# Six of eight output tiles of a convolution module multiplied in plain fp32 from unsplit weights

## Chip, cores and metric

One Trainium2 chip, all 8 cores, one launch. Each core computes 128 of the 1024 tokens. The time is device microseconds of the slowest core; the span is from the first to the last instruction of a core in the profiled execution.

## The reference

Two layers of a decoder trunk. Layer 0 is a mixer (gMLP and sparse attention) and a SwiGLU feed-forward; layer 1 is a Conformer convolution module and a feed-forward. Each sub-layer is followed by `x = layer_norm(ALPHA * x + y)`. What matters here is layer 1 (D_MODEL 1024, FFN_HIDDEN 2816):

```python
def conv_module(x, w_in, b_in, dw_w, dw_b, ln_g, ln_b, w_out, b_out):
    C = w_out.shape[0]
    h = x @ w_in + b_in
    h = h[..., :C] * jax.nn.sigmoid(h[..., C:])
    h = lax.conv_general_dilated(h, dw_w[:, None, :], window_strides=(1,),
                                 padding=[(CONV_WIDTH - 1, 0)],
                                 dimension_numbers=('NWC', 'WIO', 'NWC'),
                                 feature_group_count=C) + dw_b
    h = jax.nn.silu(layer_norm(h, ln_g, ln_b))
    return h @ w_out + b_out
...
        x = layer_norm(ALPHA * x + y, norm_mix_g[layer], norm_mix_b[layer])
        f = swiglu(x, ffn_w_gate[layer], ffn_w_up[layer], ffn_w_down[layer])
        x = layer_norm(ALPHA * x + f, norm_ffn_g[layer], norm_ffn_b[layer])
```

## The kernel before

Features lie on partitions in 8 tiles of 128, tokens in the free dimension (128 of the core, and 32 more of its left neighbour until the convolution has used them). Products keep fp32 precision by splitting. A weight chunk of 128x1024 (512 KB) is loaded raw, ScalarE casts it to fp32r (its high part, L389), and VectorE subtracts that from the raw one and writes the rest as bf16 (its low part, L398). The left side (activations) is held as high and low fp32r halves next to each other, and as bf16. `linear` (L607) multiplies an output tile in two passes: for each of 8 k tiles an fp32r matmul of the high weights with both halves (256 columns, L629), then for each a bf16 matmul of the low weights (128 columns, L636). The two halves of the sum stand in one bank, and VectorE adds them later.

All weights come as one stream in the order of their use, planned in `plan_stream` (L104): nine raw buffers (four `w_raw`, five `late_raw`), seven pairs of split buffers (`w_hi`/`w_lo`, one of them late). A raw buffer is free again when its low part has been written, a split buffer when the output tile that uses it is complete. SyncE issues the loads in order (L442, the DMA is L449) and waits for each raw buffer. How far ScalarE and VectorE split ahead is written out: `BEHIND` for the norms, `linear_ahead` (planned with `PACE`) for the output tiles and the gate stage, `conv_ahead` for the convolution; `upto(n, engine)` splits all chunks up to number n at that place of the engine's program, and waits there for what it needs.

The stages of layer 1, with the program's names:

- Convolution. For each of 8 channel tiles TensorE makes the gate and value products, ScalarE the sigmoid, VectorE the sums of halves (L1290) and the GLU (L1539); 15 to 24 of the 31 taps are plain fp32 matmuls with diagonal weights on TensorE (`taps`, L828: 19 taps for tiles 5 and 6, 24 for tile 7), the others are VectorE instructions (L1512 to L1519), and L1528 adds the two. `taps(c)` waits for the GLU of tile c, which VectorE computes in the middle of its taps of tile c-1. After each tile VectorE splits up to `conv_ahead(c, 4)`: two chunks a tile; those of tiles 4, 5 and 6 are conv_out 0 to 5.
- Norm 2, of the convolution's output. TensorE sums over features with a matrix of 1/1024 (L780, L789 to L795) and keeps busy with 128x128 filler matmuls (L505); VectorE subtracts the mean (L1441) and scales (L1446); ScalarE applies the affine part and Silu twice per tile, once into fp32r (L1162), once in place (L1163, semaphore `ln_y`); VectorE makes the low half (L1452, `ln_lo`).
- conv_out, the 1024x1024 output product. `outputs` on TensorE multiplies the first six tiles at once, k by k as the norm's tiles arrive (each step waits for `ln_lo`), then calls `norm_shift(3)` (L772), which waits until VectorE has finished tile 0, then conv_out 6 and 7 and the sums of the next norm, with fillers between them. VectorE per tile: one addition with the second half of the bank (L1483; L1480 for tile 0), one with the first half and the bias (L1485), the next tile's residual term (L1494), the running sum of squares (L1431), and a split where `linear_ahead` says so. ScalarE per tile: a cast where it says so, and the square of the tile before (L1143), in that order.
- Norm 3, as norm 2 but with the identity in place of Silu; ScalarE casts two more chunks before the first normalised tile, and VectorE writes four low parts after the last.
- Gate stage: 22 pairs of gate and up tiles, the first six tiles at once, as in conv_out. VectorE adds the halves of a pair (L1566), ScalarE applies Silu (L1216). Then down1 and norm 4.

Chunks after conv_out are called gate 0, up 0, gate 1, up 1 and so on here.

## Time and profile before

| | |
|---|---|
| median of 2 runs | 579.57 us (579.50 to 579.63) |
| profiled execution, its own time | 578.07 us |
| its span (slowest core; others from 573.4) | 575.6 us |
| granted TensorE clock, mean of the span | 0.97 of full speed |
| busy: TensorE matmul / VectorE / ScalarE | 518.3 / 445.5 / 370.9 us |
| DMA | 109.61 MB, mean 190 GB/s |

The engines are PE (TensorE matmul), PEld (its weight load, beside PE), DVE (VectorE), ACT (ScalarE), POOL (GpSimd) and SP (SyncE; SPq is its DMA queue). L is a line of the kernel. "Issue" in the chain of waits is time in which the engine waited for nothing that the profile shows. A plain fp32 matmul has two records (x2) in the trace. The granted clock 1.00 is 2.4 GHz and 0.50 is 1.2 GHz. All rows are of core 5, unless a line says another. conv_out begins at 434 us, the gate stage at 460, down1 at 527.

### The profile page before, as it was taken

Reading aid. Unit: us, or ns where it says so; the run is one execution under the profiler, and the core shown is the slowest. Engines: PE = TensorE matmul, PEld = TensorE weight load, DVE = VectorE, ACT = ScalarE, POOL = GpSimd, SP = SyncE. Lnnn points to the kernel's source line nnn. Section 1 sums busy time; section 2 is a strip of 40 time slices with the busy share of each in tenths; the row PEclk is TensorE's granted clock in tenths of the full one; section 3 lists DMA queues with packets and bytes.
Section 4 is the critical chain, followed back from the end, with each engine's and each line's share of the span. In section 5 each row is a group of like instructions: output and inputs, shape, how many; then the busy total and the mean of one; then the engine's idle time right before and its main releaser. Section 6 shows DMA issues by size and latency. Waiting matters only on the chain.

```text
span 575.6 us, 11689 instructions; the slowest of 8 cores (573.4 to 575.6 us)
## 1 busy us (share of the span) xinstructions
PE 518.3 (90%) x4446; PEld 456.3 (79%) x4446; DVE 445.5 (77%) x897; ACT 370.9 (64%) x699; POOL 60.2 (10%) x120
## 2 busy tenths in 40 slices
PE   5899999968898998999998998899779799997994
PEld 4557898756575787999998997799778689997994
DVE  2653513567788569899997897899987989999696
ACT  3443324477876757798886857734437779897773
POOL 5210000151000030200007301002001000000000
PEclk7799999999898999999999999999999899999898
DMA  7990447589122049599998696352441559999961
GB/s 202 245 292 14 141 103 135 149 148 221 59 73 74 2 137 332 162 300 332 329 310 248 194 323 226 110 172 86 147 147 38 147 163 317 328 335 307 322 208 36
DMA packets 39843, 109.61 MB, mean 190 GB/s; under 512 B 3667, under 2 KB 14803, under 8 KB 39619
## 3 DMA queue, kind: packets, MB, share of 16 engines
q1 hardware_dynamic: 39040, 106.41, 61.5%
q0 software_dynamic: 640, 2.09, 1.4%
q8 instruction: 35, 0.57, 0.4%
q10 hardware_dynamic: 108, 0.38, 0.3%
q14 instruction: 20, 0.16, 0.1%
HBM read 108.26 MB, written 0.60 MB: 189 GB/s over the span
## 4 chain that ended last, share of the span: by engine, by line
PE 56%; DVE 24%; issue 9%; ACT 6%; DMA 3%; SPq 0%; POOL 0%; DVEq 0%; ACTq 0%
PE ps L629 20%; PE ps L636 9%; DVE w_lo L398 8%; PE ps L537 5%; PE ps L563 4%; PE ps L742 3%; ACT w_hi L389 3%; PE ps L828 3%; PE ps L545 2%; PE ps L728 2%; PE ps L569 2%; DMA w_raw<-in_x_t 2%; DMA w_raw<-in_weights 2%; PE ps L780 1%; PE ps L587 1%
## 5 line engine op out<-in xcount | busy, mean ns | idle before, releaser
L398 DVE TENSOR_TENSOR w_lo<-w_raw,w_hi 128x1024 bf16<-128x1024 f32 x81 | 99.0, 1238 | 18.9 <-ACT w_hi L389 18.5
L398 DVE TENSOR_TENSOR w_lo<-late_raw,w_hi 128x1024 bf16<-128x1024 f32 x75 | 90.7, 1221 | 4.8 <-ACT w_hi L389 4.6
L389 ACT CAST w_hi<-w_raw 128x1024 fp32r<-128x1024 f32 (+1 forms) x85 | 86.4, 1035 | 11.6 <-DMA w_raw<-in_weights 8.1
L629 PE MATMUL ps<-act_r,w_hi 128*128 128x320 f32 (+1 forms) x480 | 85.3, 318 | 3.4 <-DVE q_f L1292 2.3
L389 ACT CAST w_hi<-late_raw 128x1024 fp32r<-128x1024 f32 x75 | 77.3, 1040 | 4.4 <-PE ps L636 3.7
L629 PEld LDWEIGHTS ps<-act_r,w_hi 128*128 128x128 f32 (+1 forms) x480 | 71.0, 187 | 4.5 <-DVE q_f L1292 2.7
L629 PE MATMUL ps<-act_r_m,w_hi 128*128 128x256 f32 x352 | 53.8, 294 | 3.0 <-DVE act_r_m L1452 2.1
L629 PE MATMUL ps<-h_r,w_hi 128*128 128x320 f32 (+1 forms) x304 | 48.3, 311 | 5.6 <-ACT w_hi L389 5.0
L629 PEld LDWEIGHTS ps<-h_r,w_hi 128*128 128x128 f32 x304 | 43.9, 200 | 6.9 <-ACT w_hi L389 5.9
L629 PEld LDWEIGHTS ps<-act_r_m,w_hi 128*128 128x128 f32 x352 | 46.5, 193 | 3.5 <-issue 2.4
L636 PE MATMUL ps<-act_b,w_lo 128*128 128x160 bf16 (+1 forms) x480 | 42.4, 234 | 2.7 <-DVE w_lo L398 2.7
L1665 POOL TENSOR_SCALAR_AFFINE_SELECT diag<-cols 128x512 f32<-128x512 f32 (+1 forms) x36 | 27.2, 793 | 162.3 <-PE ps L636 70.7
L537 PE MATMUL ps<-x_r,w_hi 128*128 128x512 f32 (+1 forms) x128 | 34.5, 426 | 4.8 <-DVE x_r L395 2.7
L636 PEld LDWEIGHTS ps<-act_b,w_lo 128*128 128x128 bf16 (+1 forms) x480 | 32.0, 98 | 8.4 <-DVE w_lo L398 3.2
L828 PE MATMUL ps<-conv_x,diag 128*128 128x128 f32 x274 | 32.3, 276 | 6.5 <-issue 6.5
L537 PEld LDWEIGHTS ps<-x_r,w_hi 128*128 128x128 f32 x128 | 26.0, 212 | 14.3 <-DVE x_r L395 6.6
L828 PEld LDWEIGHTS ps<-conv_x,diag 128*128 128x128 f32 x274 | 31.2, 192 | 7.1 <-issue 7.0
L742 PE MATMUL ps<-probs_t,v_sel_win 128*64 128x128 f32 x256 | 24.4, 298 | 5.1 <-ACT probs_t L1083 3.1
L505 PE MATMUL ps<-ident_b 128*128 128x128 bf16 x272 | 21.1, 232 | 8.0 <-DVE rstd L1454 2.3
L728 PE MATMUL ps<-ident,probs 128*128 128x128 f32 (+1 forms) x138 | 24.9, 300 | 2.3 <-DVE probs L1343 2.1
L636 PE MATMUL ps<-act_b_m,w_lo 128*128 128x128 bf16 x352 | 26.5, 220 | 0.2 <-DVE w_lo L398 0.2
L505 PEld LDWEIGHTS ps<-ident_b 128*128 128x128 bf16 x272 | 18.2, 105 | 10.1 <-DVE rstd L1454 3.0
(244 smaller groups left out, 1006.5 us busy)
## 6 DMA issues: line engine op xcount, KB each, us to landing
w_raw<-in_weights SPq DMA_DIRECT2D x94, 512.0 KB, 6.7
late_raw<-in_weights SPq DMA_DIRECT2D x88, 512.0 KB, 7.4
w_raw<-in_x_t SPq DMA_DIRECT2D x8, 512.0 KB, 6.2
nbias<-bias_scratch SPq DMA_DIRECT2D x6, 512.0 KB, 12.6
w<-in_w SPq DMA_DIRECT2D x1, 1024.0 KB, 9.7
nbias_late<-bias_scratch SPq DMA_DIRECT2D x2, 512.0 KB, 16.9
nbias<-bias_scratch SPq DMA_DIRECT2D x8, 112.0 KB, 10.1
res<-in_x_own POOLq DMA_DIRECT2D x1, 640.0 KB, 9.1
```

Source lines behind the costliest of these rows:

```text
L389: nc.scalar.copy(out, raw).then_inc(hi_done, 1)
L398: e.tensor_tensor(lo_part(c, 0, c.cols), raw, hi_part(c, 0, c.cols), ALU.subtract).then_inc(c.lo[0], 1)
L505: nc.tensor.matmul(ps[:, b, 0:P], ident_b[:], ident_b[:], start=True, stop=True)
L537: nc.tensor.matmul(ps[:, banks[h], 0:n], hi_part(c, k * P, (k + 1) * P), x_r[:, x, k, t0 + h * n:t0 + (h + 1) * n], start=(k == 0 and x == ...
L545: last = nc.tensor.matmul(ps[:, banks[h], 0:n], lo_part(c, k * P, (k + 1) * P), x_b[:, k, t0 + h * n:t0 + (h + 1) * n], start=False, stop= ...
L563: nc.tensor.matmul(out, x_r[:, x, k, t * P:(t + 1) * P], hi_part(c, *cut), start=(k == 0 and x == 0), stop=False)
L629: nc.tensor.matmul(ps[0:m, b, 0:2 * t], hi_part(c, o_, o_ + m), x(k)[0], start=(k == 0), stop=False)
L636: last = nc.tensor.matmul(ps[0:m, b, 0:t], lo_part(c, o_, o_ + m), x(k)[1], start=False, stop=(k == tiles - 1))
L728: last = nc.tensor.transpose(ps[0:w, b, j * P:(j + 1) * P], probs[:, u % 2, c0:c0 + w], ident[:])
L742: last = nc.tensor.matmul(ps[at % 2 * DH:(at % 2 + 1) * DH, b, 0:P], v, probs_t[0:w, gi % 3, j * P:(j + 1) * P], start=(at < 2), stop=(at ...
L828: last = nc.tensor.matmul(taps_sum(c), diag[c][:, j, :], conv_x[:, c, CONV_W - 1 - j:CONV_W - 1 - j + TM], start=(j == 0), stop=(j == PE_T ...
L1665: last = nc.gpsimd.affine_select(out=diag[c][:, at:at + n, :], in_=cols[:, t0:t0 + n].unsqueeze(2).broadcast_to([P, n, P]), compare_op=ALU ...
```

## The change

The first six conv_out tiles are multiplied in plain fp32 straight from the raw weights (`raw_part`) and the normed activations in place (`norm_tile`), in two groups of three (`whole`), k by k; each step waits only for `ln_y`. Between the groups stands `norm_shift(3)`. Their chunks are never cast nor split and take no split buffer; their raw buffers are free when the tile is complete. Conv_out 6 and 7 stay as they were, now one after the other, and the filler matmuls of this `outputs` are gone. VectorE adds such a tile from one bank half: L1483 goes for tiles 1 to 5, and tile 0 keeps two instructions. ScalarE still writes the fp32r copy of each normed tile, VectorE its low half and GpSimd its bf16 copy, for tiles 6 and 7.

The places of the other splits move. ScalarE casts conv_out 6, 7 and gate 0 after channel tiles 5, 6 and 7 of the convolution (one each, before: two each of conv_out 0 to 5). VectorE splits nothing after tiles 4 to 7, writes the low parts of conv_out 6, 7 and gate 0 in a row after norm 2, then one chunk each before conv_out tiles 3, 4 and 5 (up 0, gate 1, up 1), gate 2 after the tiles, and up 2 and gate 3 after norm 3. ScalarE goes two chunks further: gate 2 at tile 6 and up 2 at tile 7, none before the first tile of norm 3. From the gate stage on the plan is the old one.

```diff
@@ plan
+WHOLE_OUT = 6
+WHOLE = [("conv_out", m) for m in range(WHOLE_OUT)]
@@ plan_stream
+        c.number, c.slot_free, c.lo_engine = n, None, None
+        if item in WHOLE:
+            last_raw[c.raw] = (sems["lin_full"], STEP[item] + 1)
+            chunks[item] = c
+            continue
@@ splitter
         def split(c, eng):
+            if c.item in WHOLE:
+                return
@@ how far ahead
-    BEHIND = {0: ("gate0", 0), 1: ("conv_gate", 0), 2: ("conv_out", 0), 3: ("gate1", 0)}
+    BEHIND = {0: ("gate0", 0), 1: ("conv_gate", 0), 2: ("conv_out", WHOLE_OUT), 3: ("gate1", 0)}
+    m_ahead = (2, 2, 2, 3, 4, 5, 6, 7)
...
+        while name != "w_out" and paced < len(ordered) and ordered[int(paced) - 1].item in WHOLE:
+            paced += 1
+        paced = min(free, paced)
+        if name == "conv_out":
+            paced = min(free, after(("conv_out", WHOLE_OUT), m_ahead[i]))
...
     def conv_ahead(c, pairs):
-        return after(CONV_ITEMS[min(2 * (c + pairs) + 1, 2 * KT + AT_ONCE - 1 + LATE_SLOTS - 1)])
+        if 2 * (c + pairs) + 1 < 2 * KT:
+            return after(CONV_ITEMS[2 * (c + pairs) + 1])
+        return after(CONV_ITEMS[2 * KT - 1]) if pairs > 3 else after(("conv_out", WHOLE_OUT), min(c + pairs - KT, 2))
@@ tensor_program
+        def whole(*items):
+            for item in items:
+                bank(lin_bank[item], (sum_done, STEP[item] + 1))
+            for k in range(KT):
+                pe.wait_ge(ln_y, WHOLE_NORM[items[0][0]] * KT + k + 1)
+                for item in items:
+                    c, x = chunks[item], norm_tile(WHOLE_NORM[item[0]], k)
+                    if k == 0:
+                        pe.wait_ge(*c.landed)
+                    last = nc.tensor.matmul(ps[:, lin_bank[item], 0:TM], raw_part(c)[:, k * P:(k + 1) * P], x,
+                                            start=(k == 0), stop=(k == KT - 1))
+                    if k == KT - 1:
+                        last.then_inc(lin_full, 1)
@@ ready, ready_b
-            if i:
+            if i != (WHOLE_OUT if name == "conv_out" else 0):
                 return
@@ order on TensorE
-                outputs("conv_out", 3, first=AT_ONCE)
+                whole(*(("conv_out", m) for m in range(WHOLE_OUT // 2)))
+                norm_shift(3)
+                whole(*(("conv_out", m) for m in range(WHOLE_OUT // 2, WHOLE_OUT)))
+                for m in range(WHOLE_OUT, KT):
+                    linear(("conv_out", m))
+                    for k in range(0 if m == WHOLE_OUT else m - 2, m - 1):
+                        norm_share(3, k)
+                norm_share(3, KT - 2)
+                norm_squares(3)
@@ norm(e), ScalarE; the last edit also on VectorE
-            if e < 4:
+            if e < 4 and e != 2:
                 upto(after(BEHIND[e], AT_ONCE - 1), act)
...
-                upto(after(BEHIND[e], AT_ONCE - 1 + LATE_SLOTS), act)
+                upto(after(BEHIND[e], 2 if e == 2 else AT_ONCE - 1 + LATE_SLOTS), act)
@@ outputs, VectorE
+                in_one = (name, m) in WHOLE
                 if m == 0:
+                    other = got if in_one else other
                     dve_wait(nc.vector.scalar_tensor_tensor(out=x, in0=x, scalar=ALPHA, in1=other, op0=ALU.mult, op1=ALU.add))
                 else:
                     dve.wait_ge(ln_pre, (KT - 1) * NORM_PARAM[e] + m)
-                    dve_wait(nc.vector.tensor_tensor(x, x, other, ALU.add))
-                if name == "conv_out":
+                    if not in_one:
+                        dve_wait(nc.vector.tensor_tensor(x, x, other, ALU.add))
+                if m == 0 and in_one:
+                    ins = nc.vector.tensor_scalar(x, x, col("conv_b_out", m), None, ALU.add)
+                elif name == "conv_out":
                     ins = nc.vector.scalar_tensor_tensor(out=x, in0=got, scalar=col("conv_b_out", m), in1=x,
                                                          op0=ALU.add, op1=ALU.add)
```

## Rows read from the trace of the kernel before

**Rows 1.** Busy time of each engine in a stretch, then clock, DMA share, GB/s

```profile
410.00:430.00 20.00, 14.72 (x130) 14.57 (x131) 17.38 (x50) 5.16 (x10) 0.00 (x0) 0.91 0.51 158
...
500.00:530.00 30.00, 27.97 (x293) 26.10 (x292) 30.00 (x46) 27.17 (x51) 0.00 (x0) 1.00 1.00 324
```

**Rows 2.** The chain of waits, 409 to 441 us: start, length, what

```profile
409.59 3.37 issue
412.97 4.48 PE ps L828 x38
...
419.99 7.22 PE ps L828 x48
...
434.48 6.18 PE ps L629 x48
```

**Rows 3.** Timeline of VectorE, 408 to 440 us: start, length, instruction

```profile
408.97 2.35 DVE L398 TENSOR_TENSOR w_lo<-late_raw,w_hi 128x1024 bf16<-128x1024 f32 x2
411.24 0.29 DVE L1431 TENSOR_TENSOR sq_sum<-sq_sum,square 128x128 f32<-128x128 f32 x1
...
412.49 0.38 DVE L1539 SCALAR_TENSOR_TENSOR conv_x<-sum_f,cols,silu_f 128x160 f32<-128x160 f32 x1
...
427.32 0.29 DVE L1528 TENSOR_TENSOR conv_y<-conv_y,ps 128x128 f32<-128x128 f32 x1
...
439.23 0.40 DVE L1452 TENSOR_TENSOR act_r_m<-conv_y,act_r_m 128x128 fp32r<-128x128 f32 x1 [0.37 <-ACT conv_y L1163]
```

**Rows 4.** Busy time by stretch again, core 5 at 422 and core 0 at 450

```profile
422.00:423.00 1.00, 1.00 (x7) 1.00 (x6) 0.94 (x3) 0.31 (x1) 0.00 (x0) 0.50 0.10 41
...
450.00:451.00 1.00, 1.00 (x8) 1.00 (x7) 0.96 (x4) 0.12 (x2) 0.00 (x0) 0.50 0.74 270
```

**Rows 5.** Timeline of TensorE, two split tiles of the gate stage

```profile
469.83 1.21 PE L629 MATMUL ps<-act_r_m,w_hi 128*128 128x256 f32 x8 [0.85 <-DVE sum_f L1566]
...
471.32 1.19 PE L629 MATMUL ps<-act_r_m,w_hi 128*128 128x256 f32 x8
```

**Rows 6.** Timeline of ScalarE, 438 to 459 us

```profile
438.64 0.48 ACT L1163 ACTIVATE conv_y<-conv_y,cols 128x128 f32<-128x128 f32 x1
...
456.25 1.03 ACT L389 CAST w_hi<-late_raw 128x1024 fp32r<-128x1024 f32 x1
...
458.13 0.49 ACT L1162 ACTIVATE act_r_m<-res,cols 128x128 fp32r<-128x128 f32 x1
```

**Rows 7.** Timeline of VectorE, 449 to 470 us

```profile
449.82 0.28 DVE L1483 TENSOR_TENSOR res<-res,ps 128x128 f32<-128x128 f32 x1
...
450.80 1.22 DVE L398 TENSOR_TENSOR late_lo<-late_raw,late_hi 128x1024 bf16<-128x1024 f32 x1
...
454.22 0.35 DVE L1485 SCALAR_TENSOR_TENSOR res<-ps,cols,res 128x128 f32<-128x128 f32 x1
...
464.83 2.35 DVE L398 TENSOR_TENSOR w_lo<-late_raw,w_hi 128x1024 bf16<-128x1024 f32 x2
...
469.37 0.41 DVE L1566 TENSOR_TENSOR sum_f<-ps,half 128x256 f32<-128x256 f32 x1
```

**Rows 8.** DMA issues at 423.80, 424.93, 518.79, 551.08: last column us to landing

```profile
w_raw<-in_weights SPq DMA_DIRECT2D x1, 512.0 KB, 3.5
...
w_raw<-in_weights SPq DMA_DIRECT2D x1, 512.0 KB, 5.6
...
late_raw<-in_weights SPq DMA_DIRECT2D x1, 512.0 KB, 10.3
...
late_raw<-in_weights SPq DMA_DIRECT2D x1, 512.0 KB, 6.2
```

**Rows 9.** Timeline of SyncE's DMA queue, the last two of these issues

```profile
518.79 0.33 SPq L449 DMA_DIRECT2D late_raw<-in_weights  x1
...
551.08 0.33 SPq L449 DMA_DIRECT2D late_raw<-in_weights  x1
```

**Rows 10.** Timeline of ScalarE, the cast of the chunk issued at 518.79

```profile
530.00 1.04 ACT L389 CAST w_hi<-late_raw 128x1024 fp32r<-128x1024 f32 x1
```

5 lines of the change are left out of this document (3 added, 2 removed).

## Prediction

> **What bounds the kernel now.** The profiled execution spans 575.6 us on the slowest of eight nearly equal cores, inside its own time of 578.07 us. I read the busy time by stretch first: from 410 to 430 us (the end of the convolution and the start of its norm) VectorE works 17.38 us of 20, and in the last feed-forward (500 to 530 us) all 30.00 of 30 [rows 1]. So a VectorE instruction taken out of either stage should be worth its length, unless another engine stands right behind. The chain of waits shows who does [rows 2]: before the tap sums of conv tile 6 TensorE has "issue" 3.37 us, and it starts them at 412.97, just as VectorE's GLU of that tile ends (412.49 + 0.38) [rows 3]; the 48 tap records of tile 7 end at 427.21, and the last addition of VectorE starts at 427.32 [rows 2, 3]. There both engines arrive together. After the norm, conv_out's first six tiles need 6.18 us for their fp32r half (48 records, paced by the norm's tiles) and then the bf16 half. What comes after conv_out is again a chain through VectorE and ScalarE until the gate stage runs in its rhythm.
>
> **Part 1, six splits leave the convolution.** ScalarE's cast is off the path there. VectorE's subtraction is on it: after tiles 4, 5 and 6 it makes two each, and two cost 2.27 us (408.97 to the next start at 411.24) [rows 3]. With all six gone VectorE would be 6.8 us early. TensorE is the limit now: the GLU of tile 6 moves up by 2.27 to end at 410.6, its 38 records take 4.48 (0.118 each) and end at 415.2; the GLU of tile 7 moves up by 4.54 and ends at 415.35; 48 records at 0.118 are 5.7 and end at 421.1 instead of 427.2. That is 6.1 less. In this trace those 48 took 7.22, since the granted clock was 0.50 in the middle of them, after the engine had stood idle for 3.37 us before tile 6 and had only one norm matmul from 417.45 to 419.99 before tile 7 [rows 2, 4]; the first gap shrinks to 1.1 and the second goes, so I take full clock. With the old 7.22 the gain is 4.5. Bounds: -6.1 and -4.5; value -6.1.
>
> **Part 2, conv_out.** Plain fp32 isn't new to the trace: a tap is the same matmul, 128x128 on 128 columns, in two records of 0.118, so 0.236. A tile of eight is 1.89 us. A split tile takes 1.49 (one started at 469.83, the next at 471.32) [rows 5]. Six tiles cost TensorE 2.4 more. The first three hide entirely: per norm tile they need 0.71 us and ScalarE delivers one each 0.77 (its eighth starts at 438.64 and takes 0.48) [rows 6]. They also wait for ScalarE's result alone and not for VectorE's subtraction, which starts the group some 0.5 earlier and changes nothing, as the last tile sets its end.
>
> The Trainium skill (FP8 and Floating Point Precision, TensorE Precision Notes) says that true FP32 takes four passes through the array. Four times 128 columns at 2.4 GHz are 213 ns by that, against 236 in the trace; the second group of three would take 5.1 instead of 5.7 us, and the forecast would be 0.6 lower. The measured rows are used.
>
> Now the order of waits. VectorE's last norm subtraction starts at 439.23 [rows 3], ends 0.4 later, and then stands before it what was spread out: the low parts of conv_out 6, 7 and gate 0 in one go, 3 x 1.14 = 3.4 us. Only then comes tile 0's addition and bias (0.6), for which TensorE's norm_shift waits with the second group of three queued behind it. TensorE is idle some 3.6 us there. Then 0.3 to its start, 5.3 until tile 3 is complete (5.7 less the last third of a step), and VectorE's tail: tiles 3 to 5 each 0.68 (0.98 from tile 4's first addition at 449.82 to the next low part at 450.80, less 0.3 for that addition, which goes), two splits of 1.14 between them, tile 6 in 1.0, tile 7's first addition 0.3: 5.6. Sum 0.4 + 3.4 + 0.6 + 0.3 + 5.3 + 5.6 = 15.6. Before, from 439.23 to tile 7's bias at 454.22 it was 15.0 [rows 3, 7]. So +0.6. Bounds: -0.5 (VectorE takes none of the three splits on the path, if it had gaps) and +2.4 (all extra TensorE time on the path).
>
> **Part 3, the weight buffers.** A raw buffer is now held until its conv_out tile has been multiplied, not until it has been split. Nine buffers, six held: up 0, gate 1 and up 1 can be fetched only after the first group, gate 2, up 2 and gate 3 only after the second. On my clock conv_out 3 is done at 443.0; SyncE issues gate 2 then and up 2 1.1 later, at 444.2. A 512 KB load alone landed in 3.5 us, the second of two in 5.6 [rows 8]; I take 5.1, so 449.3. ScalarE stands before its cast of up 2 (new at tile 7's place) and behind that cast are the squares of tiles 6 and 7, for which the norm waits. Cast end 450.4, last square 450.7 instead of 454.61 - 5.5 = 449.1 to 449.3. Cost +1.4, bounds 0 (landing by 448) and +3.5. In return ScalarE's two casts at 456.25 before the first normalised tile at 458.13 are gone [rows 6]; VectorE's scale of that tile is the next limit, 0.4 earlier: -0.4.
>
> **Part 4, start of the gate stage.** After the norm's last subtraction VectorE did four low parts (two rows like that of 464.83, 4.6 us) before the first gate sum at 469.37 [rows 7]; now two. The sum then waits for ScalarE's copy, the Silu behind its table load, and TensorE's next item, at 469.83 before [rows 5], for its own low phase, which ends 2.7 after the fp32r phase. That last wait is worth 1.2 here (bounds -0.5 and -2.0). From there on VectorE's pace is as before; no instruction of the gate and down stages changes.
>
> Sum at full clock: -6.1 + 0.6 + 1.4 - 0.4 - 1.2 = -5.7. **The clock.** New idle time arises on TensorE: 3.6 us before norm_shift, and some 4 us while it waits for the squares, without the filler matmuls that outputs() had. Core 0 shows 0.50 at 450 us in just this stage [rows 4], on core 5 it stays at 1.00 there; core 5 lost 7.22 - 5.66 = 1.6 us to such a drop. I expect one drop on a core that matters, and put three quarters of it, 1.2, on the path (bounds 0 and 3.1 for two). The Trainium skill (TensorE: Matmul & The Clock Gate, HAM oscillation — how this bites in real kernels) describes this as a loss of kernels whose matmul groups are separated by waits: each group then starts at the halved rate. By that both groups behind the new waits would pay, 3.1 us in all and the time would be 577.0; the trace agrees in kind (gap of 3.37, later 0.50).
>
> Forecast: -4.5. The profiled execution 578.07 becomes 573.6, the span 571.1; the median of the runs is 579.57, 1.5 above that execution, so **575.1 us**.
>
> **Rivals.** (a) Transfers set the end. For it: the load issued at 518.79 took 10.3 us and landed at 529.1, and ScalarE cast it at 530.00 [rows 8 to 10], 0.9 later; the engines moved 324 GB/s at a share of 1.00 [rows 1], which is 1.62 us for 512 KB. If so, the end moves with the last landing, 551.08 + 6.2 = 557.3 [rows 8, 9]. After, buffers hold the loads back up to gate 8, whose buffer comes free with the low part of up 3 at 466.9 on my clock, full speed; it lands at 470.4, 49 more at 1.62 end at 549.7: -7.6, the time is 572.0. Against: VectorE is busy 30.00 of 30 there [rows 1], so the loads only just keep up and need not bind. (b) The convolution gains only 4.5, as TensorE's clock drops in it again, and the later drop comes too: -4.5 + 1.6 + 0.4 = -2.5, 577.1. For it: cores differ in where the drop falls. (c) Slower: at 443 us six buffers come free at once, three more follow, and nine loads share the engines instead of landing in order. Then all land 9 x 1.6 = 14.4 us on, at 457.5, 8.2 later than taken; -5.7 + 8.2 = +2.5, 582.1. It decides from a landing of up 2 at 455.0, 10.8 us after its issue. Against: that is as long as a load takes in the densest stretch (10.3) with some six ahead of it, and up 2 has one ahead. (d) The splits are merely moved: no, six vanish and only three move, but if the three in one go and the held buffers ate everything, the time would be unchanged, 579.6; this needs (b) with another 2.5 us.
>
> **Chances.** Forecast 0.55 (573 to 577), (a) 0.15, (b) 0.18, (d) 0.05, (c) 0.07. The range 571.8 to 579.3 takes in (a), (b) and most of (d). Two per cent, about what a measurement of this kernel can tell from no change, are 11.6 us: faster than 568.0 would need more than every gain together, 0.03; within 0.95; slower than 591.2 0.02.
>
> **What would show it.** The last addition of the convolution (L1528 before) 6 us earlier, TensorE without an "issue" gap before tile 7's taps; three subtractions in a row after the conv norm, with TensorE idle 3 to 4 us; 0.236 per plain matmul; ScalarE waiting for a DMA before the cast of up 2; first Silu of the gate stage 4 to 6 us earlier, and the same distance at the end. Wrong it would be if the six splits weren't on the path (last tap addition at 425 or later), if plain matmuls took more than 0.3 us at full clock, or if the distance at the end isn't that at the gate stage's start.

## The result and the profile after

The changed kernel takes 576.1 us (median of 15 runs), the one before 580.2 us in the same comparison (14 runs). Both medians count two slow executions each (above 590 us; in those after, the cores of one die ran at a granted clock of 0.82 to 0.89), which the ratio and the means over executions leave out. The ratio is 0.9936 with a 95% interval of 0.9913 to 0.9959: 3.7 us less, between 2.4 and 5.0. The forecast was 4.5 less. The profiled execution after took 575.49 us (before 578.07), with a span of 573.7 us on core 3, the slowest; the other cores span 565.1 to 573.1 us, where in the profiled execution before all eight lay between 573.4 and 575.6.

How far the cores lie apart differs from one execution to the next. The spans of all cores are on record for 14 executions after and for 16 of the kernel before (timed beside experiments 1 to 4): the longest and the shortest core of one execution lie 7.6 us apart after, 4.5 before, on the mean. The mean core's span is 570.5 us against 574.1 (3.6 less), the slowest core's 574.0 against 576.3 (2.3 less).

The chain of waits of core 3 answers to [rows 2]. Its columns are start, length, what.

```profile
412.77 1.10 issue
413.86 4.48 PE ps L860 x38
418.62 5.60 PE ps L860 x48
424.21 0.45 PE ps L812 x4
...
436.23 0.39 DVE act_r_m L1493
436.62 2.27 DVE w_lo L407 x2
438.89 1.14 DVE late_lo L407
...
440.61 0.49 PE ps L804 x2
441.09 5.32 PE ps L634 x48
446.41 6.50 DMA w_raw<-in_weights
452.93 1.05 ACT w_hi L398
```

Read it in four steps (all of core 3; the rows of before are core 5's). The gap of 3.37 us before tile 6's taps is 1.10, and tile 7's taps follow at once and take 5.60 in place of 7.22. The norm's last subtraction is followed by the three low parts (3.41 us). Then the second group of three plain tiles runs 5.32 us, and the piece behind it is new in kind: a load, issued when that group is done, that lands 6.50 us later, with ScalarE's cast behind it.

The timeline of VectorE on the same core answers to [rows 3, 7]: start, length, instruction, and in brackets the idle time before it with what ended it.

```profile
424.32 0.29 DVE L1574 TENSOR_TENSOR conv_y<-conv_y,ps 128x128 f32<-128x128 f32 x1 [0.70 <-PE ps L860]
...
440.26 0.29 DVE L1529 TENSOR_SCALAR res<-res,cols 128x128 f32<-128x128 f32 x1
446.05 0.35 DVE L1531 SCALAR_TENSOR_TENSOR res<-ps,cols,res 128x128 f32<-128x128 f32 x1 [1.11 <-PE ps L634]
...
451.60 0.35 DVE L1531 SCALAR_TENSOR_TENSOR res<-ps,cols,res 128x128 f32<-128x128 f32 x1
...
455.29 0.29 DVE L1495 TENSOR_TENSOR rstd<-ps,rstd 128x128 f32<-128x128 f32 x1 [1.50 <-ACT rstd L1189]
...
464.10 2.35 DVE L407 TENSOR_TENSOR w_lo<-w_raw,w_hi 128x1024 bf16<-128x1024 f32 x2
...
466.68 0.42 DVE L1612 TENSOR_TENSOR sum_f<-ps,half 128x256 f32<-128x256 f32 x1 [0.23 <-ACT half L1251]
```

The last tap addition now waits 0.70 us for TensorE: the convolution's end has changed hands. From tile 7's bias (451.60) to the variance (455.29) it is 3.69 us; before it was 1.40 on every core (stretch D of the table below). TensorE's timeline shows the stall before tile 0's row sum, and ScalarE's shows what the variance waits for:

```profile
440.61 0.49 PE L804 MATMUL ps<-res,mean_w 128*128 128x128 f32 x2 [3.49 <-DVE res L1529]
```

```profile
451.49 1.04 ACT L398 CAST w_hi<-late_raw 128x1024 fp32r<-128x1024 f32 x1 [2.96 <-DMA late_raw<-in_weights]
452.93 1.05 ACT L398 CAST w_hi<-w_raw 128x1024 fp32r<-128x1024 f32 x1 [0.18 <-DMA w_raw<-in_weights]
453.88 0.50 ACT L1184 ACTIVATE square<-res 128x128 f32<-128x128 f32 x2
```

The casts are those of gate 2 and up 2; two squares queue behind them. The loads, in SyncE's queue (the issues) and in the view of DMA issues (the last column is us from issue to landing), for the first and the second of them:

```profile
446.04 0.33 SPq L466 DMA_DIRECT2D late_raw<-in_weights  x1
446.41 2.75 SPq L466 DMA_DIRECT2D w_raw<-in_weights  x4
```

```profile
late_raw<-in_weights SPq DMA_DIRECT2D x1, 512.0 KB, 5.4
w_raw<-in_weights SPq DMA_DIRECT2D x1, 512.0 KB, 6.5
```

The same first load (gate 2), issued at 440.12 on core 1, landed after 3.4 us there:

```profile
late_raw<-in_weights SPq DMA_DIRECT2D x1, 512.0 KB, 3.4
```

The second group ran at full clock on core 3, but not everywhere. Busy time by stretch on core 0 (the third column from the right is the granted clock; [rows 4] has the same view):

```profile
435.00:438.00 3.00, 2.26 (x17) 2.26 (x18) 1.85 (x8) 1.02 (x4) 0.00 (x0) 0.87 0.95 385
438.00:441.00 3.00, 3.00 (x17) 3.00 (x17) 1.62 (x3) 1.96 (x3) 0.00 (x0) 0.56 0.01 3
441.00:444.00 3.00, 3.00 (x28) 2.97 (x27) 1.19 (x4) 0.80 (x2) 0.00 (x0) 1.00 0.00 0
```

**Where the time went.** A single core isn't enough where cores differ, so I took the start of nine VectorE instructions from each core's timeline and the differences between them. Each number is the mean over the 8 cores of one profiled execution, in us; in that of before_small_low two cores ran at a granted clock of 0.81 from 460 us on, so its row is the mean of the other six. A: from tile 4's last tap addition (L1574) to tile 7's. B: to the convolution norm's last subtraction (L1493). C: to conv_out 7's bias (L1531). D: to norm 3's variance (L1495). E: to the first gate sum (L1612). F: to the third. H: from the last gate sum to down1's first addition (L1527). The stretches left out are equal in all kernels: 35.78 from tile 0's last addition to tile 4's, 57.27 from the third gate sum to the last, 26.07 over down1. The sum includes them. What lies ahead of tile 0's last addition is in no stretch. The last two columns compare the runs with those of the kernel before; they are measured on other executions than the stretches.

| kernel | A | B | C | D | E | F | H | sum | ratio | 95% |
|---|---|---|---|---|---|---|---|---|---|---|
| before | 18.54 | 11.17 | 15.31 | 1.40 | 13.75 | 5.74 | 8.48 | 193.5 | 1 | |
| changed | 12.39 | 11.91 | 16.39 | 2.88 | 11.44 | 6.50 | 7.95 | 188.6 | 0.9936 | 0.9913 to 0.9959 |
| before_small_low | 12.70 | 11.91 | 15.46 | 1.47 | 13.75 | 5.74 | 8.60 | 188.8 | 0.9953 | 0.9921 to 0.9985 |
| after_filler | 12.39 | 11.91 | 15.38 | 2.92 | 11.42 | 6.50 | 8.07 | 187.7 | 0.9927 | 0.9903 to 0.9950 |
| after_late_casts | 12.38 | 11.91 | 16.60 | 1.39 | 12.61 | 5.74 | 8.05 | 187.8 | 0.9922 | 0.9882 to 0.9963 |
| after_low_in_gap | 12.39 | 12.09 | 12.82 | 2.65 | 11.43 | 6.51 | 8.43 | 185.4 | 0.9876 | 0.9857 to 0.9896 |
| after_groups_first | 12.38 | 11.91 | 16.02 | 1.57 | 11.39 | 6.51 | 8.10 | 187.0 | 0.9880 | 0.9854 to 0.9906 |
| after_gap_first | 12.39 | 12.09 | 16.10 | 1.77 | 11.39 | 6.51 | 8.41 | 187.8 | 0.9887 | 0.9860 to 0.9914 |
| after_gap_late | 12.39 | 12.10 | 12.51 | 1.39 | 12.62 | 5.74 | 8.15 | 184.0 | 0.9888 | 0.9839 to 0.9937 |
| after_gap_late_first | 12.39 | 12.09 | 16.06 | 1.68 | 12.62 | 5.74 | 8.07 | 187.8 | 0.9898 | 0.9867 to 0.9928 |
| after_gap_late_5 | 12.39 | 12.09 | 12.67 | 1.39 | 12.62 | 5.75 | 8.33 | 184.4 | 0.9854 | 0.9833 to 0.9874 |
| after_gap_one_late | 12.38 | 12.10 | 12.77 | 1.51 | 11.39 | 6.51 | 8.00 | 183.8 | 0.9827 | 0.9802 to 0.9851 |
| after_four_whole | 12.39 | 12.09 | 18.57 | 1.57 | 11.39 | 6.51 | 8.41 | 190.1 | 0.9920 | 0.9892 to 0.9948 |

So the change took 6.15 us out of A, gave 0.74 back in B, 1.08 in C and 1.48 in D, and gained 1.55 in E and F and 0.5 in H: 4.95 less on the mean core. The cores no longer agree in the sum: it is 186.4 to 191.1 by core, where before it was 193.3 to 193.9, so the longest is only 2.8 less. The time of a launch is that of the slowest core, but the longest sum doesn't pick that core out. Core 3, the slowest here, has a sum of 188.3, below the mean. It was last because it came late to the start of the table: tile 0's last tap addition stands at 376.15 us of its span, on the others between 368.6 and 372.8 (in the profiled execution before: 370.7 to 373.0).

```profile
376.15 0.29 DVE L1574 TENSOR_TENSOR conv_y<-conv_y,ps 128x128 f32<-128x128 f32 x1
```

In only three of the thirteen profiled executions is the slowest core the one with the longest sum. The stretches therefore show what each edit costs and gains; how that becomes the time of a launch they show only roughly.

### The profile page after: what moved, and what is told of

Its sections match the earlier page's. It is cut to its first block, busy times and chain, and to the rows that moved or that the text cites. A ratio compares the mean times of both kernels' runs of the same rounds, so it can differ in the third digit from the quotient of the medians.

```text
span 573.7 us, 11586 instructions; the slowest of 8 cores (565.1 to 573.7 us)
## 1 busy us (share of the span) xinstructions
PE 522.3 (91%) x4406; PEld 459.0 (80%) x4406; DVE 437.4 (76%) x886; ACT 365.2 (64%) x693; POOL 59.8 (10%) x120
## 4 chain that ended last, share of the span: by engine, by line
PE 55%; DVE 23%; ACT 8%; issue 8%; DMA 4%; SPq 0%; POOL 0%; ACTq 0%; DVEq 0%
PE ps L661 19%; PE ps L668 9%; DVE w_lo L407 7%; PE ps L554 5%; PE ps L580 4%; PE ps L774 3%; PE ps L860 3%; DMA w_raw<-in_weights 3%; PE ps L562 2%; ACT w_hi L398 2%; PE ps L760 2%; PE ps L586 2%; DMA w_raw<-in_x_t 2%; DVE late_lo L407 1%; PE ps L604 1%
## 5 line engine op out<-in xcount | busy, mean ns | idle before, releaser
L407 DVE TENSOR_TENSOR w_lo<-w_raw,w_hi 128x1024 bf16<-128x1024 f32 x79 | 96.4, 1237 | 18.2 <-ACT w_hi L398 18.0
L407 DVE TENSOR_TENSOR w_lo<-late_raw,w_hi 128x1024 bf16<-128x1024 f32 x72 | 87.2, 1222 | 5.9 <-ACT w_hi L398 5.7
L398 ACT CAST w_hi<-w_raw 128x1024 fp32r<-128x1024 f32 (+1 forms) x83 | 84.5, 1036 | 10.5 <-DMA w_raw<-in_weights 7.0
L661 PE MATMUL ps<-act_r,w_hi 128*128 128x320 f32 (+1 forms) x480 | 86.7, 321 | 2.5 <-DVE q_f L1333 1.4
L398 ACT CAST w_hi<-late_raw 128x1024 fp32r<-128x1024 f32 x72 | 74.2, 1041 | 6.7 <-PE ps L668 3.7
L661 PE MATMUL ps<-act_r_m,w_hi 128*128 128x256 f32 x312 | 46.4, 290 | 0.0
L661 PEld LDWEIGHTS ps<-act_r_m,w_hi 128*128 128x128 f32 x312 | 39.9, 190 | 0.0
L1122 ACT COPY probs_t<-ps 128x512 f32<-128x512 f32 (+1 forms) x38 | 19.3, 512 | 11.0 <-PE ps L760 10.7
L522 PE MATMUL ps<-ident_b 128*128 128x128 bf16 x232 | 19.0, 244 | 7.8 <-DVE rstd L1495 2.3
L774 PEld LDWEIGHTS ps<-probs_t,v_sel_win 128*64 128x64 f32 x256 | 14.8, 141 | 12.7 <-issue 8.4
```

The lines of the kernel that those rows point to most:

```text
L398: nc.scalar.copy(out, raw).then_inc(hi_done, 1)
L407: e.tensor_tensor(lo_part(c, 0, c.cols), raw, hi_part(c, 0, c.cols), ALU.subtract).then_inc(c.lo[0], 1)
L522: nc.tensor.matmul(ps[:, b, 0:P], ident_b[:], ident_b[:], start=True, stop=True)
L661: nc.tensor.matmul(ps[0:m, b, 0:2 * t], hi_part(c, o_, o_ + m), x(k)[0], start=(k == 0), stop=False)
L774: last = nc.tensor.matmul(ps[at % 2 * DH:(at % 2 + 1) * DH, b, 0:P], v, probs_t[0:w, gi % 3, j * P:(j + 1) * P], start=(at < 2), stop=(at ...
L1122: last = nc.scalar.copy(probs_t[:, gi % 3, 0:full * P], ps[:, 4 + gi % 2, 0:full * P])
```

## The experiments

**1. The six splits alone.** In the kernel before, VectorE's low parts of conv_out 0 to 5 were cut to 8 of 1024 columns. This leaves out most of the low half of these six weights' products (1016 of 1024 columns keep what the buffer held); all instructions, waits and buffers stay.

```diff
-    e.tensor_tensor(lo_part(c, 0, c.cols), raw, hi_part(c, 0, c.cols),
-                    ALU.subtract).then_inc(c.lo[0], 1)
+    w = 8 if c.item[0] == "conv_out" and c.item[1] < 6 else c.cols
+    e.tensor_tensor(lo_part(c, 0, w), raw[:, 0:w], hi_part(c, 0, w),
+                    ALU.subtract).then_inc(c.lo[0], 1)
```

> The kernel before, but VectorE computes only 8 of the 1024 columns of the low parts of conv_out 0 to 5 (that part of the product is left out); everything else stays. Theory: the six subtractions in the convolution are the gain, so the last tap addition comes 5.5 to 6.5 us earlier relative to the stage's start and the whole kernel is 5 to 6.5 us faster than before (ratio 0.989 to 0.992), more than the change itself. Rival (VectorE has slack there, the gain of the change comes from conv_out and the gate stage): under 2 us.

Measured: A falls from 18.54 to 12.70, everything behind it stays within 0.2 us of before, save B. The row sums to 188.8, and the ratio is 0.9953 (2.7 us, between 0.9 and 4.6). The stretch came as expected (5.5 to 6.5 us), the time didn't: 5 to 6.5 us and more than the change itself were expected (0.989 to 0.992), and the measured gain lies between that and the rival's 2 us. The row of a cut pair against the 2.35 of [rows 3], from VectorE's timeline on core 0:

```profile
404.66 0.24 DVE L399 TENSOR_TENSOR w_lo<-late_raw,w_hi 128x8 bf16<-128x8 f32 x2
```

and TensorE's, whose gap before tile 6's taps is 1.25 in place of 3.37:

```profile
406.54 4.48 PE L829 MATMUL ps<-conv_x,diag 128*128 128x128 f32 x38 [1.25 <-issue]
...
411.44 5.59 PE L829 MATMUL ps<-conv_x,diag 128*128 128x128 f32 x48 [0.20 <-issue]
```

It follows that VectorE's six subtractions make up 5.84 of the 6.15 us that A lost. The other 0.3 fits the pairs that remain, cut to 0.24 each (the gaps before tiles 6 and 7 are 0.15 longer each than in the changed kernel, 1.25 for 1.10 and 0.20 for 0.05); that wasn't tried by itself. On the mean core the six alone are worth nearly as much (4.8) as the whole change (4.95). The launch gained less, since the slowest core gained less than the mean one, as in the changed kernel: over nine executions the mean core's span is 569.4 us (4.6 under before), the slowest core's 573.8 (2.5 under). This kernel has neither the held buffers nor the drop in C, and yet its longest and shortest cores lie 7.2 us apart. So these two are not what widens the spread, or not alone; its cause is open. What the plain groups, the held buffers and the lighter gate start bring after that adds up to almost nothing: gains of 2.1 in E, F and H against costs of 2.6 in C and D.

**2. TensorE kept busy before tile 0's row.** Filler matmuls fill the pause in front of `norm_shift(3)`.

```diff
+                stay_busy(7, 56)
                 norm_shift(3)
```

> The changed kernel with 56 filler matmuls (3.1 us at full clock) on TensorE in the wait before norm_shift(3). Theory (the idle wait halves the clock for the second group): from VectorE's last conv norm subtraction to the bias of tile 7 it is 15.4 us on every core, where the changed kernel shows 17.0 on five of eight; the drop goes, the time falls by 0.5 to 1.5 us against the changed kernel (ratio to before 0.991 to 0.993). Rival (the drops come from the norm of the convolution, or at a fixed time): 17.0 stays on most cores and the time does not fall.

Measured: C is 15.38 on every core, where the changed kernel has 15.38 on three (2, 3, 6) and 17.0 on five. The fillers on core 0 (TensorE's timeline) and the granted clock just behind them:

```profile
435.32 3.29 PE L522 MATMUL ps<-ident_b 128*128 128x128 bf16 x56
438.97 0.49 PE L804 MATMUL ps<-res,mean_w 128*128 128x128 f32 x2 [0.36 <-DVE res L1530]
```

```profile
438.00:441.00 3.00, 2.64 (x29) 2.46 (x27) 1.92 (x7) 0.79 (x3) 0.00 (x0) 1.00 0.85 298
```

The clock costs 1.6 us on a core where it falls, 1.0 on the mean. The time as a whole moved little (0.9927 against 0.9936, intervals overlapping): C is 1.0 less on the mean core, which is within what the intervals leave open. The wait of D stays, 1.7 to 4.9 us by core.

**3. ScalarE casts gate 2 and up 2 behind norm 3**, not between the squares of conv_out's tiles.

```diff
-    m_ahead = (2, 2, 2, 3, 4, 5, 6, 7)
+    m_ahead = (2, 2, 2, 3, 4, 5, 5, 5)
```

> The changed kernel with m_ahead (2, 2, 2, 3, 4, 5, 5, 5): ScalarE casts gate 2 and up 2 before the first tile of norm 3, not at tiles 6 and 7, and VectorE writes three low parts after norm 3 in place of two. Theory (the casts wait for loads that the held raw buffers delay, and the squares wait behind them): from the bias of tile 7 to the norm's variance it is 1.4 us on every core (changed kernel: 1.6 to 4.8); from there to the first gate sum 12.5 to 13 in place of 11.4. Net -2 to +0.5 us against the changed kernel. Rival (a landing is needed anyway): what is won before the variance is lost before the first normalised tile, as the casts wait there; sum of both stretches as now, 13 to 16 us.

Measured: D is 1.39 on all eight cores, so the whole excess of D (1.5 mean, 3.4 on the worst core) goes with these two casts and what they bring: the wait for their landings and, on cores 0, 5 and 7, sums at a lower clock behind it (see the clock, below). But E grows by 1.17. VectorE now has three low parts ahead of the first gate sum, not two; core 5's timeline, beside the pair at 464.10 shown above:

```profile
456.25 1.21 DVE L407 TENSOR_TENSOR w_lo<-late_raw,w_hi 128x1024 bf16<-128x1024 f32 x1
457.39 2.35 DVE L407 TENSOR_TENSOR w_lo<-w_raw,w_hi 128x1024 bf16<-128x1024 f32 x2
459.66 0.41 DVE L1612 TENSOR_TENSOR sum_f<-ps,half 128x256 f32<-128x256 f32 x1
```

F gives 0.76 of it back. The sum falls by 0.8; the ratio, 0.9922, can't tell that from nothing.

**4. The three low parts in VectorE's gap.** VectorE makes those of conv_out 6, 7 and gate 0 while it waits for the convolution norm's sums, not behind that norm.

```diff
                         square_sum(2, c - 2)
+                upto(after(BEHIND[2], 2), dve)
                 norm(2)
```

> The changed kernel with the three low parts of conv_out 6, 7 and gate 0 moved from behind norm 2 to the place ahead of it, where VectorE is idle for 3.1 us. Theory (the three in one go are what holds norm_shift and TensorE back): the stretch from the last conv norm subtraction to the bias of tile 7 shrinks from 15.4 or 17.0 to 12.0 us on every core, TensorE no longer stands idle so long and keeps its clock, the variance of norm 2 comes 0.3 us later; -3 to -5 us against the changed kernel, ratio to before 0.985 to 0.989. Rival (TensorE's plain matmuls are the bound of the stage): the stretch shrinks by less than 1.5 us.

Measured: C falls by 3.6 us, from 16.39 to 12.82 (1.0 of it is the clock drop of experiment 2, which goes too), B rises by 0.18. Core 0, VectorE then TensorE:

```profile
417.36 0.29 DVE L1574 TENSOR_TENSOR conv_y<-conv_y,ps 128x128 f32<-128x128 f32 x1 [0.69 <-PE ps L860]
417.56 2.35 DVE L407 TENSOR_TENSOR w_lo<-w_raw,w_hi 128x1024 bf16<-128x1024 f32 x2
419.83 1.22 DVE L407 TENSOR_TENSOR late_lo<-late_raw,late_hi 128x1024 bf16<-128x1024 f32 x1
...
430.24 0.29 DVE L1529 TENSOR_SCALAR res<-res,cols 128x128 f32<-128x128 f32 x1
```

```profile
430.58 0.49 PE L804 MATMUL ps<-res,mean_w 128*128 128x128 f32 x2 [0.26 <-DVE res L1529]
```

TensorE's pause of 3.49 us is 0.26, and no clock drop follows in C on any core. C is 12.15 on four cores, as expected for all, and 13.3 to 13.6 on the others, where VectorE waits for ScalarE's casts, and these for the loads into the first group's buffers (on core 4 ScalarE stands 1.52 us for one of them, VectorE 2.08 us for that cast). Ratio 0.9876, better than the changed kernel's by 0.006, and the intervals don't touch. This was the largest single loss in the change: 3.4 us of VectorE work put on the path although a gap of that size stood 12 us earlier.

**5. The second plain group ahead of norm_shift**, so that it follows the first without a pause and releases its buffers earlier.

```diff
-                norm_shift(3)
                 whole(*(("conv_out", m) for m in range(WHOLE_OUT // 2, WHOLE_OUT)))
+                norm_shift(3)
```

> The changed kernel with one order altered: on TensorE the second group of three plain tiles stands ahead of norm_shift for tile 0's row, so that it follows the first group without a gap. Nothing is left out. Theory (the pause of TensorE before norm_shift holds six raw buffers 3.6 us longer and lets the clock fall in the group behind it): the raw buffers of conv_out 3 to 5 come free some 3.6 us earlier, the loads of gate 2 and up 2 land as much earlier, ScalarE no longer waits for them, and the stretch from tile 7's bias to norm 3's variance, 1.6 to 4.8 us by core in the changed kernel, goes back to 1.4 to 2.0 on all cores; the stretch from the convolution norm's last subtraction to tile 7's bias, 15.4 us on three cores and 17.0 on five, is 15.4 or less on all. The sum from the convolution to the end is 2.0 to 2.5 us under the changed kernel's mean of 188.6, ratio 0.989 to 0.991. Rival 1 (VectorE's three subtractions and the tail behind them set the 15.4 us, and TensorE's second group is never late): the stretch to tile 7's bias stays at 15.4, and only the wait for the landings changes. Rival 2 (landings depend on traffic and not on when the buffer comes free): the stretch to the variance stays at 2.9 on the mean, ratio 0.992 to 0.993.

Measured: D is 1.40 to 1.87 on every core (mean 1.57). The order of the casts is that of the changed kernel, only the buffers came free earlier, so what made the casts wait was that the buffers were held. The load itself is no quicker: gate 2 lands 3.8 to 5.8 us after its issue here and 3.4 to 5.4 in the changed kernel, but it is issued 5.8 us behind the norm's last subtraction, there 9.8 or 11.4. The rival by traffic fails as the cause of the wait.

It has a part in the spread, though. In the changed kernel gate 2 took 3.4 to 3.9 us on cores 1, 2, 4 and 6 (D 1.6 to 2.0) and 4.8 to 5.4 on cores 0, 3, 5 and 7 (D 3.3 to 4.8). Take the cores in pairs, 0 with 1, 2 with 3 and so on: in each of the four pairs, in the changed kernel and in those of experiments 2 and 4, the core that reached the convolution later in its own span waited longer in D, twelve pairs out of twelve. Why is not known; no run separates the cores of a pair.

C was expected at 15.4 or less and came out at 15.8 to 16.2 on all cores. VectorE now stands idle for tile 0's row (core 0's timeline):

```profile
435.87 0.29 DVE L1464 TENSOR_TENSOR res<-res,shift 128x128 f32<-128x128 f32 x1 [2.49 <-ACT shift L1174]
```

and its chain of biases, residual terms, running sums and three low parts up to tile 7's bias starts only there. A loss of 0.6 that the expectation hadn't seen, against a gain on the five cores that had a drop. All cores are within 0.5 us of each other in the sum (longest 187.2), where those of the changed kernel reach 191.1. The mean sum is 1.6 under the changed kernel's, where 2.0 to 2.5 were expected. The ratio, 0.9880, is a little under the expected 0.989 to 0.991; the mean sum alone, 6.5 us under before, would give 0.9888, well inside the interval.

**6. Experiments 4 and 5 together.**

```diff
+                upto(after(BEHIND[2], 2), dve)
                 norm(2)
...
-                norm_shift(3)
                 whole(*(("conv_out", m) for m in range(WHOLE_OUT // 2, WHOLE_OUT)))
+                norm_shift(3)
```

> The changed kernel with the low parts of conv_out 6, 7 and gate 0 in VectorE's gap before the convolution norm's variance, and with the second plain group ahead of norm_shift. Nothing is left out. The low parts being gone from behind the norm, TensorE's pause before norm_shift is 0.5 us or less already, so the order of the group should hardly matter: if the held buffers act only through that pause, the stretch from bias to variance stays at 2.2 to 3.9 and the ratio is 0.987 to 0.988 as for the low parts in the gap alone. Rival (the norm's own sums for tile 0 come too late behind the group): tile 0's row and the additions of VectorE that wait for it come 5 us later, 1 to 3 us slower than that kernel, ratio 0.990 to 0.993.

Measured: C is 16.10, as with the groups first alone, and not the 12.8 of experiment 4. The order of the group was expected hardly to matter and costs 3.3 us of C here: on the stretch the rival is right, and the sum is 2.3 us longer, within its 1 to 3. The ratio, 0.9887, does not tell the two apart; its interval holds values of both. Two things can set C, VectorE's low parts or TensorE's second group ahead of the row sum; taking one away helps only where the other isn't there.

**7. Experiments 3 and 4 together, and all three.**

```diff
+                upto(after(BEHIND[2], 2), dve)
...
+    m_ahead = (2, 2, 2, 3, 4, 5, 5, 5)
```

> The changed kernel with two edits that were run one by one: VectorE makes the low parts of conv_out 6, 7 and gate 0 in its gap before the convolution norm's variance, and ScalarE takes the casts of gate 2, up 2 behind norm 3 and not between the squares. Nothing is left out. If their gains are separate, the stretch to tile 7's bias is as in the kernel with the low parts in the gap (12.2 us on four cores, 13.3 to 13.6 on four), that from the bias to the variance is 1.4 on all cores, and the gate stage's first sum comes 12.6 behind it in place of 11.4: the sum is 1.0 to 1.3 less 1.2 plus 0.8 (the gate stage's second pair) = 0.5 to 1.0 us below that kernel's 185.4, ratio 0.985 to 0.987. Rival (the wait for landings was already hidden there by other work of ScalarE): no difference, 0.988.

> All three edits together: low parts in VectorE's gap, casts of gate 2 and up 2 behind norm 3, the second plain group ahead of norm_shift. Nothing is left out. With the landings off the path and no pause left, the third edit should change nothing over the first two: ratio 0.985 to 0.987. Rival (the shift of the norm behind the group delays VectorE's additions): 1 to 3 us slower than the two edits alone, ratio 0.988 to 0.991.

> The same text as the kernel with low parts in the gap and late casts, timed in more rounds, since its first interval, 0.9839 to 0.9937, is wide. Its stretches sum to 184.0 us on the mean core and 185.1 on the longest, against 193.5 and 193.9 before. If the stretches tell the time, the ratio is 1 - (8.8 to 9.5) / 579 = 0.983 to 0.985. Rival (the ends of the cores differ by what lies before the convolution, and the slowest of eight hides part of the gain): 0.986 to 0.990.

Measured: the stretches add as expected (C 12.51, D 1.39, E 12.62, F 5.74; sum 184.0). The sum is 1.4 under experiment 4's, where 0.5 to 1.0 was expected. The first timing was too wide to use (0.9839 to 0.9937); a second one gives 0.9854, which with its interval (0.9833 to 0.9874) holds both the value worked out from the stretches and the lower end of the rival's. With the second group first as well, C is back at 16.06 and the sum at 187.8, again as the rival had it.

**8. Only up 2's cast late.**

```diff
-    m_ahead = (2, 2, 2, 3, 4, 5, 5, 5)
+    m_ahead = (2, 2, 2, 3, 4, 5, 5, 6)
```

> Low parts of conv_out 6, 7 and gate 0 in VectorE's gap as before, but of the two casts between the squares only gate 2's stays (at tile 7's place), and up 2's goes behind norm 3. Nothing is left out. If a landing is late by what it waits for, the wait from tile 7's bias to the variance is between 1.4 and 2.5 us by core (2.65 mean with both casts there, 1.39 with none), and the gate stage's first sum comes 12.0 behind, between 11.4 and 12.6: the sum is 184.0 to 184.8, no better than with both casts late, ratio equal to that kernel's within 0.002. Rival (gate 2's wait was only a matter of its early place): variance at 1.4 on all cores, first sum at 11.5 to 12.0, sum 183.3, 0.001 to 0.002 better.

Measured: D is 1.40 on six cores, 1.72 and 1.96 on two; E is 11.39, the low value, since VectorE makes gate 2's low part beside the wait for the variance, and two are left ahead of the first gate sum (core 1):

```profile
445.58 0.35 DVE L1531 SCALAR_TENSOR_TENSOR res<-ps,cols,res 128x128 f32<-128x128 f32 x1
445.84 1.22 DVE L407 TENSOR_TENSOR w_lo<-late_raw,w_hi 128x1024 bf16<-128x1024 f32 x1
446.98 0.28 DVE L1495 TENSOR_TENSOR rstd<-ps,rstd 128x128 f32<-128x128 f32 x1
```

Neither reading had both: the first sum came at the rival's end of the range or below it (11.5 to 12.0), the variance not quite at 1.4 everywhere. The sum, 183.8, is the lowest of all, between what the two expected. 568.5 us against 578.6 before in the same comparison, ratio 0.9827 (0.9802 to 0.9851): the shortest time measured here, clear of both kernels, though under 2 per cent. It is 0.0027 ahead of the one with both casts late, with intervals that overlap, so that the rival's size (0.001 to 0.002) is neither shown nor excluded. What it still pays is in C: on core 5 it is 14.82 us against 12.15 on the cores that don't wait, since ScalarE stands three times (1.58, 1.90 and 1.36 us) for the loads into the first group's buffers.

**9. Four whole tiles, two and two.**

```diff
-WHOLE_OUT = 6
+WHOLE_OUT = 4
-    m_ahead = (2, 2, 2, 3, 4, 5, 6, 7)
+    m_ahead = (4, 4, 4, 5, 6, 7, 8, 9)
```

with experiment 4's edit, and the two counts of chunks split around norm 2 raised from 2 to 4.

> One size: four conv_out tiles in plain fp32, two and two, and four with halves, with the low parts of conv_out 4, 5, 6 in VectorE's gap and those of conv_out 7 and gate 0 behind the convolution norm; against the kernel with six whole tiles and the low parts in the gap. Nothing is left out. VectorE has two low parts of 1.14 us and two additions of 0.3 more from the norm's end to tile 7's bias, TensorE 2 x 0.40 less. If VectorE sets that stretch, it is 12.8 + 2.3 to 2.9 = 15.1 to 15.7 us. If TensorE sets it (the whole groups with nothing behind), it is 12.4 or less. Four raw buffers held in place of six: the wait for landings ahead of the variance goes back to 1.4 on all cores if holding the buffers is its cause.

Measured: C is 18.57, between 15.8 and 19.9 by core, and both readings missed. Two low parts came back behind the norm, the first waiting for its cast, and with them TensorE's pause and the halved clock (core 0: VectorE, TensorE, then busy time by stretch):

```profile
431.27 1.23 DVE L407 TENSOR_TENSOR w_lo<-w_raw,w_hi 128x1024 bf16<-128x1024 f32 x1 [0.47 <-ACT w_hi L398]
...
440.64 0.35 DVE L1531 SCALAR_TENSOR_TENSOR res<-ps,cols,res 128x128 f32<-128x128 f32 x1 [4.13 <-PE ps L634]
...
446.77 1.23 DVE L407 TENSOR_TENSOR w_lo<-late_raw,w_hi 128x1024 bf16<-128x1024 f32 x1 [1.66 <-ACT w_hi L398]
```

```profile
434.21 0.79 PE L804 MATMUL ps<-res,mean_w 128*128 128x128 f32 x2 [3.14 <-DVE res L1529]
```

```profile
434.00:437.00 3.00, 2.79 (x13) 2.79 (x14) 1.20 (x5) 1.24 (x4) 0.00 (x0) 0.50 0.69 280
```

The landings were late too, though two buffers fewer were held: the cast behind the 1.66 us wait stood 2.76 us for its load. D is 1.57, but that isn't a test of the held buffers any more, since the same waits now fall in C. What this run shows is that fewer whole tiles, with the splits placed so, cost more than two subtractions: the pause comes back with them. Four whole tiles with nothing left behind the norm were not tried.

## Why the prediction came out

**The convolution (-6.1 forecast; bounds -6.1 and -4.5).** The mechanism and its rows came as described: the gap before tile 6 is 1.10 (1.1), tile 7's taps take 5.60 (5.7), the last addition waits for TensorE. A + B fell by 6.15 on the cores that had a clock drop in tile 7's taps before (1, 3, 5, 6), and by 4.5 to 4.8 on those that hadn't (0, 2, 4, 7), mean 5.4. (Cores 2 and 4 had their drop in tile 6's taps, 7.26 for 4.48 us, and A was 18.5 on them as on all others: VectorE set it.) The second number is not TensorE's clock falling again, as rival (b) had it: in the changed kernel A is 12.39 on all cores. It is the kernel before that was 1.4 to 1.6 us shorter on these cores, in B: its taps ended earlier than VectorE's work, and the norm's fillers were under way when the last addition came. Core 0 before, TensorE and VectorE:

```profile
419.95 5.60 PE L828 MATMUL ps<-conv_x,diag 128*128 128x128 f32 x48 [2.32 <-issue]
...
425.83 1.95 PE L505 MATMUL ps<-ident_b 128*128 128x128 bf16 x32
```

```profile
427.26 0.29 DVE L1528 TENSOR_TENSOR conv_y<-conv_y,ps 128x128 f32<-128x128 f32 x1
```

In the changed kernel these fillers (1.8 us) stand behind the taps with nothing of VectorE's left to wait for. Reading one core, the slowest, overstated the gain of A and B on the mean core by 0.7: this term of the sum was too large.

**conv_out (+0.6; bounds -0.5 and +2.4).** 15.38 on cores at full clock against 14.99: +0.4, by the steps given (three low parts 3.41 against 3.4, pause 3.49 against 3.6, tile 3 complete 4.96 after the group's start against 5.3, VectorE's tail from tile 3's bias to tile 7's 5.55 against 5.6). The kernel before had its own drops here: on cores 0, 2, 4 and 7, whose clock fell to 0.50 in conv_out, it took 15.6, so its mean is 15.31. The plain matmul took 5.32 / 24 = 0.222 us in this group, against 0.236 taken from the taps; 24 of them are 0.3 us less than forecast. The estimate from the four passes that the Trainium skill gives (FP8 and Floating Point Precision, TensorE Precision Notes) was 0.213 each and 0.6 us less; the trace lies between, a little nearer to it.

**The clock (+1.2; bounds 0 and 3.1).** This is the term that the prediction placed loosely. One drop, in the second group, on five of eight cores: 17.0 against 15.38, +1.6 there and +1.0 on the mean, shown by experiment 2. A second drop comes on four cores around norm 3's variance. On core 3 it lies under the norm's fillers (0.50 from 456 to 459) and costs nothing that E shows (11.39). On cores 0, 5 and 7 it begins before the variance, while the last sums are made; core 5's timeline of TensorE:

```profile
452.33 0.80 PE L824 MATMUL ps<-square,mean_w 128*128 128x128 f32 x2 [1.43 <-ACT square L1184]
```

On core 3 these two records take 0.49, and it is 1.05 us from their start to the variance; on core 0 it is 1.3, on cores 5 and 7 1.75. With E (11.39, 11.44 and 11.75) the second drop costs some 0.3, 0.7 and 1.1 us on these three, an estimate from these distances, and 0.3 on the mean, most of it counted in D. The Trainium skill's rule (TensorE: Matmul & The Clock Gate, HAM oscillation — how this bites in real kernels), worked out in the prediction as 3.1 us for both groups, holds for the first wait on five of eight cores and for the second, in part of that price, on three. The kernel before shows as much behind its gap of 3.37 us, which stands before tile 6's taps on all cores: the clock fell in these taps on cores 2 and 4, in tile 7's on four cores, and on cores 0 and 7 it stayed at 1.00 up to 428 us.

**The landings (+1.4; bounds 0 and +3.5).** D grew by 1.48 on the mean and by up to 3.41. The size is right, its working is not. The forecast charged up 2, the second load, with 1.1 us between the two issues; on core 3 the issues are 0.37 us apart, and the wait of 2.96 is gate 2's, one tile earlier in ScalarE's queue, with 0.18 for up 2 behind it. That the wait comes from the held buffers is shown (experiments 3 and 5). About 0.2 of the mean 1.48 is the second clock drop. That this term came out so near is luck in part.

**The casts and low parts gone from the gate stage's start (-0.4 and -1.2).** E and F together fell by 1.55, against 1.6. **Not foreseen:** H, from the last gate sum to down1's first addition, is 0.5 shorter on the mean. It takes 7.9 to 9.1 us by core before and 7.9 to 8.2 after, and its mean in the other kernels is between 8.0 and 8.6. Before, it is long (8.9 to 9.1) on cores 0, 2, 4 and 7, the same four on which B was short and C long, so that all eight sums agreed within 0.6 us; what sets it wasn't tried.

The terms sum to -4.5 by forecast and -4.95 by stretch; the runs give -3.7 (-2.4 to -5.0). The mechanism of the main term, its place and most of the steps behind it are shown. That the total is as close as it is owes something to luck: the convolution was overstated by 0.7, H was left out with 0.5, and the landing's cost was put on the wrong load. What the forecast lacked besides is the maximum over cores. It treated the cost of clock and landing as one number on the path, while C is 15.38 or 17.0 and D 1.6 to 4.8 by core; and over all executions the slowest core gained 1.3 us less than the mean one. How much of that comes from C and D is not shown: the slowest core of the profiled execution had less of them than core 5 (D 4.81 and C 17.0), and came late from ahead of the convolution.

**The rivals.** (a) Transfers set the end: no; the distance from the third gate sum to the last is 57.27 in both kernels, with the DMA share at 1.00 and VectorE busy 30.00 of 30 in the last feed-forward of each ([rows 1] before; core 3 after):

```profile
500.00:530.00 30.00, 27.29 (x278) 25.29 (x277) 30.00 (x46) 26.52 (x50) 0.00 (x0) 0.96 1.00 330
```

(c) Nine loads landing together: no; on core 3 gate 2 landed 5.4 us and up 2 6.5 us after issue, and on no core did either take over 7 (the later loads of the burst took up to 14.6, on core 5). (d) Unchanged: no, though its parts were real: C, D and B gave back 3.3 of 6.15.

## What to carry to other kernels

Work taken off an engine pays in full where that engine sets the end, but work that is pushed behind a point is paid there once more: before moving a few microseconds of VectorE's work, look for the nearest gap of that engine, even one 12 us earlier, and count what queues behind the place it lands in. A buffer that is held longer moves the cost to whoever waits first for the load that reuses it; if something short stands behind that wait, put the waiting instruction behind it. With eight cores, look at the spans of all cores over all executions before you read a gain from one profile: here the profiled pair shows 5.4 us less on the mean core, all executions 3.6 on the mean core and 2.3 on the slowest, and the longest sum of stretches seldom named the slowest core.

## What the runs showed of the hardware

- A group of 24 plain fp32 matmuls, 128x128 on 128 columns, takes 5.32 us (0.222 each), and 24 diagonal taps 5.60 (0.233 each), both at the granted clock of 1.00.
- After TensorE had stood idle for about 3.5 us, the granted clock fell to 0.50 in the matmul group behind on five of eight cores and not on three, with the same instructions on all; with 56 filler matmuls in the pause it fell on none.
- SyncE issued 512 KB loads 0.37 us apart where the buffers were free. The first of such a burst landed after 3.4 to 5.4 us by core in one execution, the second after 4.4 to 6.9, later ones after up to 14.6.
